# Pool state loaded in a step of its own, one semaphore for each state store, and a reordered end

## The edit

The sample's pool state gets a step `stp` of its own, put once behind the fourth conv weight group and then behind each sample item of the pool stage; the store of the unchanged part of the pool state (`src="st_p"`, a copy inside device memory) moves ahead of the conv stage; each state store gets a semaphore of its own and waits for no other. The rows of squares and the sums of the norms wait for the last norm that wrote hT (`into_h`) and no longer for every earlier norm. ScalarE does one dummy Square at the start. In the last out projection P0's and P1a's final norms come later and in two halves, P1b's sum comes before S0's, and the store of a y tile counts on a semaphore `y<col>` of its own. In the background work the first K piece of a head waits, as the transposes did, until a prompt item has passed.

```diff
-        if background and not (background[0][0] == "T" and gap[0] < 1):
+        if background and not (background[0][0] in "TB" and gap[0] < 1):
             what, piece = background.pop(0)
-            if what == "X":
+            if what in "XE":
...
-            background.append(("U", lambda v=v: unit(v)))
+            kind = {("V", 3): "E", ("K", 0): "B"}.get(order[v][1:], "U")
+            background.append((kind, lambda v=v: unit(v)))
...
-        P.add("yst", t=t, half=half, fins=fins, done=P.dma_done("x%d" % t.col, 2))
+        key = ("y%d" if half else "x%d") % t.col
+        P.add("yst", t=t, half=half, fins=fins, key=key, done=P.dma_done(key, 2))
...
-        if prev and j == (7 if t is S0 else 1):
+        if prev and j == (7 if t is S0 else 2):
             nsum(prev, "aA%d" % (prev.col // 512))
-        if prev and j == (7 if t is S0 else 3):
-            fin = nmul(prev, None, outs[prev.col], True)
-            store_y(prev, 1, [fin] * 2)
+        if prev and t is not S0 and j in (3, 6):
+            fins[j] = nmul(prev, None, outs[prev.col], True, 0 if j == 3 else 4, 4 if j == 3 else 8)
+            if j == 6:
+                store_y(prev, 1, [fins[3], fins[6]])
         if t is S0 and j == 7:
             nsum(S0, "S")
+            store_y(P1b, 1, [nmul(P1b, None, outs[768], True)] * 2)
             store_y(S0, 1, [nmul(S0, None, outs[1024], True)] * 2)
...
+        def pool_state(g):
+
+            st = P.add("stp", l=l, g=g, done=P.dma_done("pst", 2))
+            for q in range(2):
+                P.take(st, "e%d" % q, POOL_SE[q])
...
             P.add("stc", l=l, done=P.dma_done("ucS"))
+            P.add("str", l=l, src="st_p", after=None, done=P.dma_done("out_st_p%d" % l))
...
+            if sample and j == 3:
+                pool_state(0)
             if bno == 0 and j >= 4:
                 kv_head(1, j - 4)
         if sample:
-            P.add("str", l=l, src="cvSo", after=("conv", "pool"), done=P.dma_done("state"))
-            P.add("str", l=l, src="st_p", after=None, done=P.dma_done("state"))
+            P.add("str", l=l, src="cvSo", after=("conv", "pool"), done=P.dma_done("out_cvSo%d" % l))
         if half:
-            P.add("str", l=l, src="uH", after=("conv", "pool"), done=P.dma_done("state"))
+            P.add("str", l=l, src="uH", after=("conv", "pool"), done=P.dma_done("out_uH%d" % l))
...
+            if t.kind == "S" and g < 3:
+                pool_state(g + 1)
...
-                      l=l, g=g, t=t, w=w, at0=at0, done=P.dma_done("pst", 2) if t.kind == "S" else None)
+                      l=l, g=g, t=t, w=w, at0=at0)
+            if t.kind == "S":
+                a.f["state"] = P.by_kind["stp"][-1]
             p = no % 2
             for q in range(2):
-                P.take(a, "e%d" % q, POOL_E[p][q] if t.kind == "P" else POOL_SE[q])
-                if t.kind == "P":
+                if t.kind == "S":
+                    a.buf["e%d" % q] = POOL_SE[q]
+                else:
+                    P.take(a, "e%d" % q, POOL_E[p][q])
...
+        def into_h(st):
+
+            return [s.end("dve") for s in of["nmul"] if s.no < st.no and not s.f["final"]][-1] if st.no > of["nmul"][0].no else 0
...
+            w.wait_ge(dsem["vt"], 16)
+            a.activation(out=tmp15[:, 0, 0:1], in_=vt[:, 0:1], func=AF.Square).then_inc(warm, 1)
...
                         if f["sq"] in ("aC", "aP"):
-                            w.wait_ge(sem[("nmul", "dve")], ended("nmul", "dve", st))
+                            w.wait_ge(sem[("nmul", "dve")], into_h(st))
...
                     w.wait_ge(sem[("nsum", "pe")], at["pe"] + 1)
-                    w.wait_ge(sem[("nmul", "dve")], ended("nmul", "dve", st))
+                    w.wait_ge(sem[("nmul", "dve")], into_h(st))
...
-                            e = vacant(w, st, "e%d" % q)
+                            if t.kind == "S":
+                                for kind, e_, value in f["state"].was["e%d" % q]:
+                                    w.wait_ge(sem[(kind, e_)], value)
+                                e = slots[st.buf["e%d" % q]]
+                            else:
+                                e = vacant(w, st, "e%d" % q)
...
-                            w.wait_ge(dsem["pst"], f["done"])
+                            w.wait_ge(dsem["pst"], f["state"].f["done"])
...
-                        q.dma_start(out=dst, in_=src).then_inc(dsem["x%d" % t.col], 16)
+                        q.dma_start(out=dst, in_=src).then_inc(dsem[f["key"]], 16)
...
-                elif k == "poolA" and f["done"]:
+                elif k == "stp":
                     w.wait_ge(dsem["pst"], f["done"] - 32)
                     for jj in range(2):
                         e = vacant(w, st, "e%d" % jj)
...
-                    w.wait_ge(dsem["state"], f["done"] - 16)
...
-                    i.then_inc(dsem["state"], 16)
+                    i.then_inc(dsem["out_%s%d" % (src, l)], 16)
```

More of the change, by code:

```diff
@@ L267, in last_out @@
             nsq(t, outs[t.col], "S" if t is S0 else "aA%d" % (t.col // 512))
-        if prev and j == (7 if t is S0 else 1):
+        if prev and j == (7 if t is S0 else 2):
             nsum(prev, "aA%d" % (prev.col // 512))
-        if prev and j == (7 if t is S0 else 3):
-            fin = nmul(prev, None, outs[prev.col], True)
-            store_y(prev, 1, [fin] * 2)
+        if prev and t is not S0 and j in (3, 6):
+            fins[j] = nmul(prev, None, outs[prev.col], True, 0 if j == 3 else 4, 4 if j == 3 else 8)
+            if j == 6:
+                store_y(prev, 1, [fins[3], fins[6]])
         if t is S0 and j == 7:
             nsum(S0, "S")
+            store_y(P1b, 1, [nmul(P1b, None, outs[768], True)] * 2)
             store_y(S0, 1, [nmul(S0, None, outs[1024], True)] * 2)
+    fins = {}
     late = []
@@ L421, in make_plan @@
         if sample:
-            P.add("str", l=l, src="hpSo", after=("poolA", "pool"), done=P.dma_done("state"))
+            P.add("str", l=l, src="hpSo", after=("poolA", "pool"), done=P.dma_done("out_hpSo%d" % l))
         if half:
-            P.add("str", l=l, src="hpH", after=("poolA", "pool"), done=P.dma_done("state"))
+            P.add("str", l=l, src="hpH", after=("poolA", "pool"), done=P.dma_done("out_hpH%d" % l))
         tiles = ([S0] if sample else []) + [P0, P1]
@@ L585, in build_program @@
         consts = es.enter_context(nc.semaphore("consts_dve"))
+        warm = es.enter_context(nc.semaphore("warm_act"))
         def wgt(i, kc):
@@ L1003, in _ @@
             w.wait_ge(dsem["vt"], 16)
+            w.wait_ge(warm, 1)
             for st in P.steps:
@@ L1248, in _ @@
                         if l:
-                            w.wait_ge(dsem["state"], st.dma["state"])
+                            w.wait_ge(dsem["out_cvSo0"], 16)
                         g.tensor_copy(cvSo[:, j, :], ue[:, n:n + 32]).then_inc(mine, 1)
@@ L1255, in _ @@
                     for jj in range(2):
-                        j, e = 2 * gg + jj, vacant(w, st, "e%d" % jj)
+                        j, e = 2 * gg + jj, slots[st.buf["e%d" % jj]]
                         if t.kind == "P":
+                            vacant(w, st, "e%d" % jj)
                             if f["at0"]:
@@ L1269, in _ @@
                             if l:
-                                w.wait_ge(dsem["state"], st.dma["state"])
+                                w.wait_ge(dsem["out_hpSo0"], 16)
                             g.tensor_copy(hpSo[:, j, :], e[:, 240:304]).then_inc(mine, 1)
```

## What the kernel has to compute

```python
h = rmsnorm(x, norm_g);  z = h @ w_in                       # 1024 -> 11264
hc, bc, cc, gc, hp, gp, q, ga, mc, mp, ma = split(z)
u_ext = concat([conv_prev, cc * hc])                         # sample: state_conv, 2 rows
conv_br = (bc * conv3(u_ext) * silu(gc)) @ w_br_conv
p_ext = concat([pool_prev, hp])                              # sample: state_pool, 15 rows
mixed = mean over the last 2, 4, 8 or 16 rows of p_ext (one window per group of channels) - hp
pool_br = (mixed @ pool_w * pool_scale * silu(gp)) @ w_br_pool
p = softmax(q @ mem_k.T / 16)                                # 4 heads, 256 memory rows
att_br = (p @ mem_v * silu(ga)) @ w_br_att
x = x + (sigmoid(mc)*conv_br + sigmoid(mp)*pool_br + sigmoid(ma)*att_br) @ w_out
new states: the last 2 rows of u_ext, the last 15 rows of p_ext
```

## Where the time went without the edit

| what | value |
|---|---|
| time, median of 3 runs | 2002.27 us (2001.44 to 2003.14) |
| profiled execution's own time | 2004.39 us |
| its span (core 2, the slowest) | 2002.6 us |
| spans of cores 0 to 7 | 1990.1, 1999.7, 2002.6, 1997.1, 1992.5, 1998.0, 1998.2, 1991.9 us |
| mean granted TensorE clock of core 2 | 0.985 |
| busy in core 2: PE, DVE, ACT, POOL | 1906.6 us (95%), 1011.4 (51%), 609.0 (30%), 383.4 (19%) |
| chain that ended last | PE 83%; DMA 7%; DVE 4%; issue 3%; ACT 2% |

### One profiled run, no edit

How to read it: one execution, slowest core, us unless ns; L and a number is a source line. 1 busy time by engine, 2 the same in 40 slices (tenths; PEclk the granted TensorE clock), 3 DMA queues, 4 the chain that set the end, 5 groups by cost and what they waited for, 6 DMA issues and landing times.

```text
span 2002.6 us, 35405 instructions; the slowest of 8 cores (1990.1 to 2002.6 us)
## 1 busy us (share of the span) xinstructions
PE 1906.6 (95%) x11838; PEld 949.4 (47%) x12040; DVE 1011.4 (51%) x1877; ACT 609.0 (30%) x1277; POOL 383.4 (19%) x900
## 2 busy tenths in 40 slices
PE   6999999999999999999898988999999999799996
PEld 2555544444444444444444544444545555344444
DVE  4556564334565573334565546533355565563335
ACT  3454232112551231112652223211145322221113
POOL 1122322111012222111012322211111222321100
PEclk9999999999999999999999998999999999899999
DMA  8767957554445557558788886644455687764422
GB/s 185 119 111 110 151 75 106 80 77 67 60 64 72 69 71 98 80 77 152 114 183 156 143 139 110 99 75 74 74 85 98 103 145 132 140 102 68 72 43 90
DMA packets 112462, 203.67 MB, mean 102 GB/s; under 512 B 17184, under 2 KB 28192, under 8 KB 112160
## 3 DMA queue, kind: packets, MB, share of 16 engines
q0 software_dynamic: 85248, 169.91, 57.1%
q1 hardware_dynamic: 27040, 31.49, 5.7%
HBM read 357.45 MB, written 15.21 MB: 186 GB/s over the span
## 4 chain that ended last, share of the span: by engine, by line
PE 83%; DMA 7%; DVE 4%; issue 3%; ACT 2%; DVEq 0%; POOL 0%; SPq 0%; ACTq 0%; POOLq 0%
PE bank L698 54%; PE bank L689 27%; DMA o_pls<-st_p 2%; DMA aC<-x_p 2%; DMA y_p<-xT 1%; PE bank L709 1%; DVE hT L1030 1%; DVE xT L1030 1%; DMA ucS<-st_c 1%; DMA o_cvs<-cvSo 1%; PE bank L797 1%; DMA scr<-st_p 1%; PE bank L840 1%; DVE scr L1104 1%; ACT aA L906 0%
## 5 line engine op out<-in xcount | busy, mean ns | idle before, releaser
L698 PE MATMUL bank<-hT,wring 128*128 128x512 bf16 (+1 forms) x6855 | 1302.9, 342 | 20.3 <-ACT qsbS L925 4.1
L698 PEld LDWEIGHTS bank<-hT,wring 128*128 128x128 bf16 x7008 | 591.5, 98 | 660.0 <-issue 24.8
L1214 POOL DMA_DIRECT2D wring<-w_in x352 | 187.9, 543 | 783.8 <-PE bank L689 521.4
L990 ACT ACTIVATE scr<-bank 128x512 f32<-128x512 f32 (+1 forms) x240 | 125.2, 522 | 547.8 <-PE bank L698 547.7
L1182 DVE TENSOR_TENSOR scr<-bank,scr 128x512 f32<-128x512 f32 x160 | 95.6, 598 | 277.2 <-PE bank L689 277.2
L689 PE MATMUL bank<-mgR,wring 128*128 128x512 bf16 (+2 forms) x823 | 131.4, 317 | 4.0 <-DVE xT L1195 3.5
L689 PE MATMUL bank<-aP,wring 128*128 128x512 bf16 (+1 forms) x626 | 125.7, 341 | 3.5 <-DVE aP L1137 2.8
L689 PE MATMUL bank<-aC,wring 128*128 128x512 bf16 (+1 forms) x632 | 126.5, 341 | 1.3 <-DVE aP L1137 0.9
L689 PE MATMUL bank<-aA,wring 128*128 128x512 bf16 (+1 forms) x627 | 126.1, 341 | 0.7
L1180 DVE TENSOR_TENSOR scr<-bank,scr 128x512 f32<-128x512 f32 (+1 forms) x80 | 47.8, 597 | 152.9 <-PE bank L689 145.4
L689 PEld LDWEIGHTS bank<-mgR,wring 128*128 128x128 bf16 x832 | 72.8, 98 | 61.1 <-issue 3.7
(11 more groups left out here) (130 smaller groups left out, 1601.9 us busy)
## 6 DMA issues: line engine op xcount, KB each, us to landing
wring<-w_in POOLq DMA_DIRECT2D x352, 256.0 KB, 6.8
mgR<-ck POOLq DMA_DIRECT2D x32, 512.0 KB, 8.4
mgR<-cv POOLq DMA_DIRECT2D x32, 512.0 KB, 8.4
wring<-w_kv POOLq DMA_DIRECT2D x32, 256.0 KB, 12.2
wring<-w_bc POOLq DMA_DIRECT2D x32, 256.0 KB, 5.4
wring<-w_bp POOLq DMA_DIRECT2D x32, 256.0 KB, 5.7
wring<-w_ba POOLq DMA_DIRECT2D x32, 256.0 KB, 5.5
wring<-w_o POOLq DMA_DIRECT2D x32, 256.0 KB, 4.5
```

Of the source, the lines that this page charges most:

```text
L698: ins_ = pe.matmul(out, wgt(block_no, kc), hT[:, kc, t.col:t.col + t.n], start=(kc == 0), stop=(kc == KC - 1))
L990: a.activation(out=sg[:, 0:n], in_=bk(st, 0)[:, 0:n], func=AF.Sigmoid).then_inc(mine, 1)
L1214: g.dma_start(out=wring[:, issued % RING, 0:src.shape[1]], in_=src).then_inc(dsem["W%d" % (issued % RING)], 16)
```

## A guess before measuring

TensorE, busy for 95% of the span, was taken as the bound, its idle time as the gain. Terms of 27.3, 5.6, 5.5 and 0.8 us gave 1963 us; smaller slowest-core gain and background cost made 1966 us, 8 in 10 for 1957 to 1979.

## On the chip

The edit saved 1.4% of the run time.

| | before | after |
|---|---|---|
| time, median | 2002.70 us | 1974.01 us (1973.94 to 1975.35, 4 runs) |
| ratio to before, 95% interval | | 0.9858 (0.9846 to 0.9870) |
| profiled execution's own time | 2004.39 us | 1975.35 us |
| its slowest span | 2002.6 us (core 2) | 1973.8 us (core 6) |
| its spans, cores 0 to 7 | as above, mean 1996.3 us | 1960.2, 1968.1, 1961.6, 1967.3, 1964.9, 1959.6, 1973.8, 1960.9 us, mean 1964.6 us |

(The median of before includes one execution of 2314.89 us, in which one half of the chip ran at a lower granted clock; the ratio leaves it out.)

A forecast was written before the change was run, and what follows sets the result against it.

The forecast's parts named there:

- the shared semaphore: SyncE's pool state load stands behind two stores chained by one semaphore, 6.33 us (conv state) and 17.59 us (device memory copy).
- half a conv stage earlier: How much sooner the change issues the pool state load; both TensorE waits for VectorE's first sample pool items should go.
- The size of the pool term: Sample pool stages, core 2: 23.8 us of TensorE waits plus 3.5 us of slow matmuls behind them, 27.3 us gained.
- The attention of the third block: TensorE's 4.1 us wait for ScalarE, behind an unrelated VectorE norm, goes, with 1.5 us of slow matmuls: 5.6 us gained.
- The end: Program end: VectorE's wait for an unrelated y store and ScalarE's for a norm shrink, with halved norms: 5.5 us gained.
- The dummy Square at the start: Program start: the earlier table load was put at 0.8 us gained.
- The background pieces: Merge stage: the added gap pushes background pieces into it, which may cost 1 to 3 us.
- The sum of 39 us: All gains added up for core 2, giving 1963 us; the slowest core was expected to gain less.

## Afterwards

### Why the prediction came out 8 us low

The prediction was 1966 us, the measured time 1974.01 us, a gain of 28 us (1.42%) where 37 were forecast.

The main cause of the gain is the sample's pool state. TensorE stood still for 21.8 us in the mean of the cores, in two waits, one in each sample layer, because VectorE lacked a 120 KB load of the old pool state. The state part of the change alone (the load in a step of its own, the copy moved ahead, a semaphore for each store), put into the kernel before, gained 22.6 us (1.13%) and removed those waits; the rest of the change adds 5.8 us to it.

*What held the load up.* The prediction blamed the shared semaphore: the load stood behind two stores chained by it. The two stores were the right ones, but the semaphore was not what mattered. With a semaphore for each store and nothing else changed, the kernel took as long as before (0.9996, 0.9986 to 1.0006): SyncE issued the load at once, and it landed 17.7 us later, behind the 704 KB copy inside device memory. With only the copy moved ahead of the conv stage 11 us were gained; with only the load in its own step 5.4 us, since the second group's load still came behind the copy; neither alone gave the 22.6. The Trainium skill, "DMA: Bandwidth & Descriptors", section "Queues, rings and completion order", states that a DMA engine consumes a ring's descriptors in order and that all of SyncE's transfers share one row of rings; the run with separate semaphores is in keeping with it, with its 17.7 us for a load that took 2.0 to 3.6 us when little else was under way. But with the copy out of the way the load still took 11.75 us in full traffic. How much of the 17.7 us is the order behind the copy, and how much is the sharing of the DMA engines with it and with the weights, no run separates.

*When the load is issued.* The prediction said half a conv stage earlier. In the trace of after SyncE issued it at 1053.1 us in core 6, ahead of the whole conv stage, since nothing that it waits for comes later. It landed by 1071.3 us, over 100 us before VectorE's first pool item of the sample, so it came in good time.

*The size of the pool term.* 27.3 us were forecast: 23.8 of waits, read from one core, and 3.5 of slow matmuls behind them. With the state part alone TensorE's waits fell by 21.1 us and the spans by 24.6 us in the mean of eight cores, so some 3.5 us beyond the waits did come back. The waits were over-sized, since the mean of the cores was 21.8 us and not 23.8, and the slowest core gained 22.6 us, 2 us less than the mean.

*The attention of the third block.* 5.6 us forecast (a wait of TensorE for ScalarE of 4.1 us, and 1.5 us of slow matmuls), 5.4 measured between the same two points of core 0. The wait fell only from 4.1 to 0.8 us, so the matmuls behind it gave back about 2.1 us: two small errors that cancel.

*The end.* 5.5 us forecast; from the last norm sum of P0 (the tile of the first 512 positions) to the end core 0 took 38.0 us before and 31.2 after, less 0.86 for the sum's later place: 5.9 us. Right in size.

*The dummy Square at the start, 0.8 us.* Nothing came of it. The first square of ScalarE starts 0.8 us earlier in core 0 (8.72 instead of 9.53 us), but the later squares wait for x to land, and the projections start at 18.11 instead of 18.15 us.

*The background pieces.* 1 to 3 us forecast; the merge stage of the last block became 1.9 us longer, 1.0 without the moved sum. The prediction had no term for the waits that came back: TensorE's waits for the last pool products rose from 3.8 to 6.1 us in the mean and those for the sample's last pool items came to 2.0. Neither is there with the state part alone (3.8 us and none), so they come with the rest of the change, which moves these pieces; that the pieces are the cause was not run apart.

*Adding the terms.* The prediction gave the state part 27.3 us and everything else 11.9, less 1 to 3 for the background pieces. On top of the state part everything else gave 5.8 us in the slowest core (from 0.9887 to 0.9858 of the time before) and 7.1 us in the mean of the cores (profiled executions). So the forecast was high by some 5 us for the state part and by some 3 to 5 us for the rest. Put into the kernel before without the state part, the rest gained 16 us, because it also shortened the pool waits by 6.8 us, which the prediction did not see. By the traces, the store of the conv state ahead of the load no longer ran beside loads of the cache and took 1.7 to 2.0 us instead of 4.5 to 8.3, and the copy behind it took 8.2 to 14.7 us instead of 11.2 to 19.1. The state part takes these waits whole, so that gain is not there a second time. That the parts alone sum to 38.6 us (22.6 and 16), close to the 39 that the prediction added up, is a coincidence. In waits of TensorE, mean of eight cores: 68.4 us before, 47.3 with the state part, 54.6 with the rest, 43.0 with both.

*From core 2 to the slowest core.* The sum of 39 us was worked out on core 2, and core 2 went from 2002.6 to 1961.6 us, 41 us. That it fits is luck. Core 2 was the slowest core in the one execution that was profiled; in 14 further executions of the kernel before it took 1991.2 to 2001.9 us, and each of the eight cores but core 3 was the slowest at least once. About 5 of its 41 us were lost and won ahead of all that the change was to save: it reached the third block's first norm sum at 951.3 us, 4.8 us behind core 0, and at 946.3 after, while the mean of the cores stayed at 948.0 and 947.7. The mean over the cores fell by 31.7 us, the slowest span by 28.8: the slowest core lay 6.3 us above the mean before and 9.3 after.

*What makes a core the slowest after the change.* In core 6 a store of y took 24.06 us where core 0's took 14.4; the conv state's load was issued behind it, at 1050.8 instead of 1039.3 us, took 17.35 us, and TensorE had 7.2 us of waits for conv items, against 1.4 in core 0. The kernel before has this too: in core 1 the store took 30.5 us and the conv waits came to 9.5, which the change does not remove. Loading the conv state at the start of the block cleared that wait in every core and left the time at 1973 us, as the waits for the sample's pool items grew to 6.0 us. So more than one late load can hold a core up, and what sets the spread of the cores stays open.

### What to carry to other kernels

A small load that is issued behind a large copy was late by some 18 us here with or without a semaphore between them: move the large transfer to where nothing waits, and then issue the load well ahead, since its time to land read from a stall (2 to 3 us) is not what it takes under traffic (11 us). Work out the gain for the mean of the cores and then add what the slowest lies above it: which core is the slowest, and by how much, changed from run to run. The measured gains of two parts that shorten the same wait are not to be added.

### What was not expected of the hardware

- The same 120 KB load landed in 2.77 us when TensorE and the weight ring stood still and the DMA engines were busy for 0.43 of the time, in 11.75 us when they were busy all of the time, and in 17.7 us behind the 704 KB copy.
- The 128 KB load of the conv state took 5.2 to 14.5 us to land over the eight cores before and 9.9 to 20.2 us after. In the first sample layer the mean rose from 12.4 to 15.8 us, with the 704 KB copy issued 0.6 to 3.4 us behind it. It was 15.6 us (8.0 to 19.7) with the copy moved there and nothing else changed, and 11.4 with separate semaphores alone, so a transfer that is issued later seems to slow one that is under way. In the second layer it rose from 6.3 to 11.5 us; there it was 9.7 with separate semaphores alone and 6.8 with the copy moved alone, so most of this rise goes with the stores just ahead of it, which no longer wait for each other. In core 6, before and after (the columns: least, median, longest of its two loads):

```profile
DMA to landing us min/median/max: 5.7/9.7/13.7
```

```profile
DMA to landing us min/median/max: 12.1/14.7/17.4
```

- After a wait of 5.87 us 32 matmuls took 9.81 us, against 7.07 us where no wait stood ahead of them. The granted clock of that stretch (its window in core 6 after the change; the columns: PE, PEld, DVE, ACT, POOL busy, granted clock, DMA share, GB/s) was 0.72 of full speed, so TensorE ran for part of it at the lower of its two levels, 1.2 GHz; this wait cost 2.7 us more than its row says. A longer wait did not cost more: in core 0 such a group of 32 matmuls, with 20 small ones ahead of it, took 8.86 us (granted clock 0.79) behind a wait of 9.27 us with everything but the state part of the change, and 8.32 us (0.84) behind one of 11.47 us in the kernel before. The Trainium skill, "TensorE: Matmul & The Clock Gate", section "What's actually happening", states the same two levels.

```profile
1070.00:1080.00 10.00, 9.97 (x45) 4.19 (x46) 8.07 (x14) 1.79 (x3) 3.29 (x9) 0.72 0.89 143
```
